# GpSimd's depthwise convolution begins at a later point, with one broadcast multiply for each tap

## The chip, the core and the metric

The kernel runs on one core of a Trainium2 chip. The metric is device time in microseconds (us) for one execution of the whole program: the median over runs. A core has five engines with instruction streams of their own: TensorE (PE; its weight loads are listed as PEld), VectorE (DVE), ScalarE (ACT), GpSimd (POOL) and SyncE (SP), which here only issues DMAs. They meet at semaphores and work on the on-chip memory SBUF; PE writes its results to PSUM.

## What is computed

One step of a two-layer decoder trunk with `D_MODEL` 1024, for a prompt of 256 tokens and for 8 samples of 4 tokens, together 288 columns. Each layer is a half feed-forward block, a mixing block, a cross attention and a second half feed-forward block. The mixing block has one input projection of 24 column tiles that feeds three groups of heads: a convolution, an attention and an RWKV recurrence. The change is in the convolution of the prompt; what its place is tied to belongs to the recurrence's keys:

```python
glu = cols_a[..., :CONV_CH] * jax.nn.sigmoid(cols_a[..., CONV_CH:])
u = jnp.concatenate([hist, glu], axis=1)          # hist: 30 rows, zeros for the prompt
y = lax.conv_general_dilated(u, conv_w[:, None, :], window_strides=(1,), padding='VALID',
                             feature_group_count=CONV_CH) + conv_b    # 31 taps, 256 channels
...
kk = heads(k * k_k)
kk = kk / jnp.maximum(jnp.sqrt(jnp.sum(kk * kk, axis=-1, keepdims=True)), 1e-12)
```

So the prompt's convolution is, for each of 256 channels (two tiles of 128 partitions) and 256 tokens, a sum of 31 products with one weight per channel and tap.

## The kernel before, in words

Activations lie with channels on the partitions and the 288 tokens along the free dimension. Every weight matrix is streamed from memory in slabs; each unit of it (128x1024) is split in two parts, `w_hi` by ScalarE (a cast, L1336) and `w_lo` by VectorE (`split`, which calls `low`, L1837), and TensorE makes three products per piece (L641 to L643). A column tile can start on TensorE only when its unit's `w_lo` is written; there are three such buffers, so unit n+3 is split while tile n is worked on. The order of all instructions is written out by hand, one stream for each engine, and each stream is strictly in order.

In the input projection (tiles 0 to 23) VectorE has, between the splits, the recurrence's preparation in its stream, in this order by line: L1932 and L1934 (token shift of a tile, "shifted"), L1981 to L1990 (decay), L2026, then `key_norms` (L1995 a clamp, L1997 the reciprocal; its semaphore name is `kk_rec`), and behind it, for tiles 15 to 20: one more shift, `conv_samples(1)` (L1970 four times, L1973, L1975), `keys` (L2002 three times, L2006), `bonus` (L2011 three times), `prime` (L2015, L2016, L2018), `keys_and_receptances` (L2021, L2022). Six splits (L1837) stand among them; the last is that of the projection's last unit. Then come a triangular inverse, which goes to and fro between TensorE (L827) and VectorE (L2093 to L2099, then L2106, L2110, L2113 by level), and the rotary embedding (`rope`, L2127 to L2130).

GpSimd runs the prompt's convolution. `products(tap)` writes the weighted, shifted input into `prod`, which has two buffers by tap (tap 0 goes into `ycv` with the bias, L515); L529 adds a tap's products to `ycv`. The products of tap+1 stand ahead of the sum of tap, so that GpSimd's stream is products, sum, products, sum, to tap 30. Behind the convolution GpSimd issues a load (L532) and the layer's stores (L476). Three of ScalarE's selections (L1594) and a sum over channels on TensorE (L1052) wait for the last sum.

Of the kernel before, what the change touches and what calls it, by code (L numbers as in the profile page):

```python
# [9 lines left out]
ALU = mybir.AluOpType  # L10
# [3 lines left out]
P = 128  # L14
DEPTH, D_MODEL, D_FF = 2, 1024, 2816
TP, DEC_BATCH, DEC_SEQ = 256, 8, 4
# [7 lines left out]
TAPS = 31  # L24
# [18 lines left out]
RAW = 6  # L43
# [61 lines left out]
PAR, NPAR = {}, 0  # L105
# [124 lines left out]
def program(nc, x_in, mem_in, stream, small, consts, conv_hist, wkv_in, copies, outs, known=None):  # L230
    (y_out, conv_out, kv_out, shift_out, wkv_p_out, wkv_s_out, memk_out, memv_out) = outs
    known = known or {}
    with ExitStack() as ctx:
# [3 lines left out]
        def sem(name):  # L237
            return ctx.enter_context(nc.semaphore(name))
# [40 lines left out]
        def take(*dims):  # L279
            n = int(np.prod(dims))  # L280
            v = arena[:, top[0]:top[0] + n]
            top[0] += n
            assert top[0] <= ARENA, top[0]
            if len(dims) == 1:
                return v
            names = "abcd"[:len(dims)]
            return v.rearrange(f"p ({' '.join(names)}) -> p {' '.join(names)}",
                               **{k: d for k, d in zip(names[1:], dims[1:])})
# [45 lines left out]
        up = take(2, HIST + TP)  # L334
# [34 lines left out]
        ycv, prod = take(2, T), take(2, 2, T)  # L369
# [50 lines left out]
        def bt(ap):  # L420
            return ap.rearrange("p (b t) -> p b t", t=DEC_SEQ)

        tensor_done, vector_done, scalar_done = sem("tensor_done"), sem("vector_done"), sem("scalar_done")
# [10 lines left out]
        TL, VL, SL, PL = (Line(s, known.get(n)) for s, n in ((tensor_done, "t"), (vector_done, "v"), (scalar_done, "s"),  # L434
                                                             (pool_done, "p")))
# [35 lines left out]
        @block.gpsimd  # L471
        def _(pool):
            n_stores = [0]

            def store(dst, src, name):
                pool.dma_start(dst, src).then_inc(stored, 16)  # L476
                n_stores[0] += 1
                stores[name] = n_stores[0]

            def presum(l, tag, n):  # L480

                for k in range(1, n):
                    pool.wait_ge(scalar_done, SL.value(l, (tag, "sq", k)))
                    if k > 1:
                        pool.wait_ge(pool_done, PL.value(l, (tag, "added", k - 1)))
                    PL.done(nc.gpsimd.tensor_tensor(sq[:, 0, :], sq[:, 0, :], sq[:, k, :], ALU.add), (tag, "added", k))  # L486

            pool.sem_inc(pool_done, PL.tail)
            PL.begin_prologue()
            presum(-1, "next", EARLY)  # L490
            pool.wait_ge(con_landed, 32)
            for l in range(DEPTH):
                n_stores[0] = 0
                PL.begin_layer()

                presum(l, "mix", EARLY)

                pool.wait_ge(vector_done, VL.value(l, ("ffn1", "x", KT - 1)))
                pool.wait_ge(tensor_done, TL.value(l, ("ffn1", "down", 1)))
                pool.dma_start(us4[:, :, :, 0:HIST], conv_hist[l]).then_inc(layer_landed, 16)  # L500


                pool.wait_ge(vector_done, VL.value(l, ("glu", 1)))
                pool.wait_ge(tensor_done, TL.value(l, ("in", "cols", RAW - 1)))
                par = par_all[:, l, :]

                def products(tap):
                    for ch in range(2):
                        w = par[:, PAR["conv_w"] + ch * TAPS + tap:PAR["conv_w"] + ch * TAPS + tap + 1]
                        bias = par[:, PAR["conv_b"] + ch:PAR["conv_b"] + ch + 1]  # L510
                        out = (prod[:, tap % 2, ch, :] if tap else ycv[:, ch, :])[:, 0:TP]
                        if tap:
                            p_ = nc.gpsimd.tensor_scalar(out, up[:, ch, tap:tap + TP], w, None, ALU.mult)  # L513
                        else:
                            p_ = nc.gpsimd.tensor_scalar(out, up[:, ch, tap:tap + TP], w, bias, ALU.mult, ALU.add)  # L515
                        PL.done(p_)
                    PL.done(p_, ("products", tap))

                products(0)
                products(1)  # L520
                for tap in range(1, TAPS):
                    if tap + 1 < TAPS:
                        if tap > 1:
                            pool.wait_ge(pool_done, PL.value(l, ("summed", tap - 1)))
                        products(tap + 1)
                    pool.wait_ge(pool_done, PL.value(l, ("products", tap)))
                    if tap > 1:
                        pool.wait_ge(pool_done, PL.value(l, ("summed", tap - 1)))
                    PL.done(nc.gpsimd.tensor_tensor(ycv[:, :, 0:TP], ycv[:, :, 0:TP], prod[:, tap % 2, :, 0:TP], ALU.add), ("summed", tap))  # L529

                pool.wait_ge(scalar_done, SL.value(l, ("u", 1)))
                pool.dma_start(memx, mem_in).then_inc(mem_landed, 16)  # L532
                store(conv_out[l, :, :, 0:HIST], up[:, :, TP:TP + HIST], "conv_p")
                store(conv_out[l, :, :, HIST:].rearrange("p a (b t) -> p a b t", b=DEC_BATCH)[:, 0],
                      us4[:, 0, :, DEC_SEQ:], "conv_s0")
                store(conv_out[l, :, :, HIST:].rearrange("p a (b t) -> p a b t", b=DEC_BATCH)[:, 1],
                      us4[:, 1, :, DEC_SEQ:], "conv_s1")
                pool.wait_ge(vector_done, VL.value(l, "shift_out"))
                store(shift_out[l], shift_o, "shift")

                pool.wait_ge(vector_done, VL.value(l, "roped"))
                pool.wait_ge(scalar_done, SL.value(l, ("in", IN_TILES - 1)))
                store(kv_out[l], qkv[:, G:3 * G, :], "kv")
                pool.wait_ge(vector_done, VL.value(l, ("state", 1)))
                store(wkv_p_out[l], st, "wkv_p")
                pool.wait_ge(vector_done, VL.value(l, "wkv_s"))
                store(wkv_s_out[l], wkv_s, "wkv_s")
                presum(l, "xattn", PRESUM["xattn"])
                pool.wait_ge(scalar_done, SL.value(l, ("kx", KT - 1)))
                store(memk_out[l], kx, "memk")  # L550
                pool.wait_ge(scalar_done, SL.value(l, ("vx", 7)))
                store(memv_out[l], vx, "memv")
                presum(l, "ffn2", PRESUM["ffn2"])
                PL.begin_tail()
                presum(l, "next", EARLY)
            assert n_stores[0] == NSTORE
            pool.wait_ge(vector_done, VL.value(DEPTH - 1, ("final", "h", KT - 1)))
            pool.dma_start(y_out, h[:]).then_inc(stored, 16)
            pool.wait_ge(stored, 16 * (NSTORE * DEPTH + 1))
# [1963 lines left out]
```

## Time and profile before

| | |
|---|---|
| device time, median of 3 runs | 1712.31 us (1711.0 to 1713.2) |
| the profiled execution: device time | 1711.11 us |
| the profiled execution: span from the first instruction to the last | 1709.3 us |
| busy: PE, DVE, ACT, POOL | 1602.4, 1071.7, 752.4, 288.7 us |
| GpSimd's convolution in layer 0 and in layer 1, on the span's clock | 258.94 to 379.3 us, 1096.88 to 1218.1 us |

The span is what the trace's rows are placed on; 1.8 us of device time lie outside it. The two layers run the same program, layer 1 about 838 us behind layer 0.

### The profile page before, as it was taken

How to read it: one execution, taken by the hardware profiler on the slowest of the kernel's cores; microseconds unless marked ns; L12 is line 12 of the kernel's file. 1: busy time of each engine (PE TensorE's matmuls, PEld its weight loads, DVE VectorE, ACT ScalarE, POOL GpSimd, SP SyncE). 2: the span in 40 equal slices, each digit the busy share in tenths (PEclk: the TensorE clock that was granted, in tenths of full speed). 3: DMA queues.
4: the chain of work that ended last, by engine and by line, in shares of the span. 5: the costliest groups of instructions: out<-in, count | busy, mean ns of one | idle time of the engine just before them, and what ended most of it. 6: DMA issues, size and time to landing. Idle time of an engine off the chain costs nothing.

```text
span 1709.3 us, 32132 instructions
## 1 busy us (share of the span) xinstructions
PE 1602.4 (94%) x13704; PEld 1512.7 (88%) x13704; DVE 1071.7 (63%) x1613; ACT 752.4 (44%) x1292; POOL 288.7 (17%) x250
## 2 busy tenths in 40 slices
PE   6999999899899889999999999998988997999996
PEld 6999998786789769999999999888768885999996
DVE  5776469867563357775577754896575642677744
ACT  5444357325453335443454434662254442544433
POOL 0000009990010010000000000399501000100000
PEclk9999999998999989999999999999889998999998
DMA  6666744204545764455355676431234468444450
GB/s 242 254 243 250 294 139 148 94 23 92 211 137 209 285 256 164 160 172 173 147 185 210 222 288 235 147 124 46 59 124 168 170 227 349 168 170 162 160 172 28
DMA packets 39247, 303.72 MB, mean 178 GB/s; under 512 B 4737, under 2 KB 4897, under 8 KB 6305
## 3 DMA queue, kind: packets, MB, share of 16 engines
q1 hardware_dynamic: 36624, 287.74, 46.5%
q0 software_dynamic: 2192, 12.35, 2.5%
q8 instruction: 109, 1.79, 0.4%
q10 hardware_dynamic: 288, 1.57, 0.3%
q14 instruction: 34, 0.27, 0.0%
HBM read 291.88 MB, written 36.83 MB: 192 GB/s over the span
## 4 chain that ended last, share of the span: by engine, by line
PE 79%; DVE 13%; ACT 4%; DMA 2%; issue 1%; SPq 0%; POOL 0%; DVEq 0%; ACTq 0%
PE bank L641 22%; PE bank L643 21%; PE bank L642 21%; DVE w_lo L1837 3%; PE bank L827 3%; DMA slots<-stream 2%; ACT w_hi L1336 1%; PE bank L1252 1%; PE bank L1288 1%; PE bank L1237 1%; DVE h_mem L1853 1%; PE bank L654 1%; ACT arena L1336 1%; PE bank L791 1%; PE bank L1125 1%
## 5 line engine op out<-in xcount | busy, mean ns | idle before, releaser
L1837 DVE TENSOR_TENSOR w_lo<-slots,w_hi 128x1024 fp32r<-128x1024 f32 x386 | 483.4, 1254 | 351.2 <-ACT w_hi L1336 350.6
L641 PE MATMUL bank<-h_hi,w_hi 128*128 128x288 f32 x1936 | 578.6, 299 | 30.1 <-DVE w_lo L1837 14.2
L642 PE MATMUL bank<-h_lo,w_hi 128*128 128x288 f32 x1936 | 572.4, 296 | 0.0
L643 PE MATMUL bank<-h_hi,w_lo 128*128 128x288 f32 x1936 | 570.4, 295 | 0.0
L1336 ACT CAST w_hi<-slots 128x1024 fp32r<-128x1024 f32 x390 | 406.9, 1045 | 296.9 <-PE bank L643 271.5
L641 PEld LDWEIGHTS bank<-h_hi,w_hi 128*128 128x128 f32 x1936 | 363.9, 188 | 37.9 <-issue 15.0
L643 PEld LDWEIGHTS bank<-h_hi,w_lo 128*128 128x128 f32 x1936 | 365.8, 189 | 0.0
L642 PEld LDWEIGHTS bank<-h_lo,w_hi 128*128 128x128 f32 x1936 | 364.7, 188 | 0.3
L486 POOL TENSOR_TENSOR arena<-arena 128x288 f32<-128x288 f32 x39 | 36.9, 945 | 1043.1 <-ACT arena L1376 618.0
L643 PE MATMUL bank<-hid_hi,w_lo 128*128 128x288 f32 x704 | 207.7, 295 | 0.0
L642 PE MATMUL bank<-hid_lo,w_hi 128*128 128x288 f32 x704 | 207.3, 294 | 0.0
L641 PE MATMUL bank<-hid_hi,w_hi 128*128 128x288 f32 x704 | 207.1, 294 | 0.0
L1336 ACT COPY arena<-bank 128x256 f32<-128x256 f32 (+8 forms) x258 | 86.0, 369 | 258.1 <-PE bank L643 117.1
L513 POOL TENSOR_SCALAR arena<-arena,par_all 128x256 f32<-128x256 f32 x120 | 145.4, 1222 | 5.5
L641 PEld LDWEIGHTS bank<-hid_hi,w_hi 128*128 128x128 f32 x704 | 132.1, 188 | 0.0
L643 PEld LDWEIGHTS bank<-hid_hi,w_lo 128*128 128x128 f32 x704 | 132.1, 188 | 0.0
L642 PEld LDWEIGHTS bank<-hid_lo,w_hi 128*128 128x128 f32 x704 | 132.0, 188 | 0.0
L1405 ACT ACTIVATE arena<-arena 128x288 f32<-128x288 f32 x88 | 39.2, 445 | 196.1 <-DVE arena L1868 196.1
L529 POOL TENSOR_TENSOR arena<-arena 128x512 f32<-128x512 f32 x60 | 87.7, 1461 | 0.3
L1868 DVE TENSOR_TENSOR arena<-bank,rs 128x288 f32<-128x288 f32 x88 | 40.3, 457 | 43.3 <-PE bank L643 43.0
L827 PE MATMUL bank<-arena 64*64 64x64 f32 x1488 | 54.0, 224 | 8.8 <-DVE arena L2098 7.2
L827 PEld LDWEIGHTS bank<-arena 64*64 64x64 f32 x1488 | 51.3, 139 | 11.3 <-DVE arena L2098 7.6
(323 smaller groups left out, 2130.8 us busy)
## 6 DMA issues: line engine op xcount, KB each, us to landing
slots<-stream SPq DMA_DIRECT2D x244, 1024.0 KB, 5.0
out_win3k<-win3k SPq DMA_DIRECT2D x2, 4080.0 KB
out_win3v<-win3v SPq DMA_DIRECT2D x2, 4080.0 KB
out_win2k<-win2k SPq DMA_DIRECT2D x2, 2032.0 KB
out_win2v<-win2v SPq DMA_DIRECT2D x2, 2032.0 KB
con<-consts SPq DMA_DIRECT2D x1, 2340.0 KB, 11.0
arena<-mem_in POOLq DMA_DIRECT2D x2, 1024.0 KB, 5.5
out_memk<-arena POOLq DMA_DIRECT2D x2, 1024.0 KB
```

The source lines that it names most:

```text
L486: PL.done(nc.gpsimd.tensor_tensor(sq[:, 0, :], sq[:, 0, :], sq[:, k, :], ALU.add), (tag, "added", k))
L513: p_ = nc.gpsimd.tensor_scalar(out, up[:, ch, tap:tap + TP], w, None, ALU.mult)
L529: PL.done(nc.gpsimd.tensor_tensor(ycv[:, :, 0:TP], ycv[:, :, 0:TP], prod[:, tap % 2, :, 0:TP], ALU.add), ("summed", tap))
L641: mm(out, lhs[0], rhs[0], start=start, stop=False)
L642: mm(out, lhs[0], rhs[1], start=False, stop=False)
L643: return mm(out, lhs[1], rhs[0], start=False, stop=stop)
L654: i = mm(bank[7][:, 0:n], ones, squares[:, k, 0:n], start=k == 0, stop=k == KT - 1)
L827: i = mm(bank[b][o_, s_], lhs[r_, s_], rhs[r_, s_], start=True, stop=True)
L1336: return SL.done(nc.scalar.copy(out, in_), name)
L1405: SL.done(fn(th[:, t % 2, :], gs[:, t % 2, :], ACT.Tanh, scale=0.5), (tag, "tanh", t))
L1837: D(tt(out, src, hi.bitcast(F32), ALU.subtract), name)
L1868: D(tt(gs[:, t % 2, :], bank[gb][:, 0:T], rs[:], ALU.mult), (tag, "gated", t))
```

## The change

GpSimd's wait ahead of the convolution is changed: it was for the gated input (`("glu", 1)`) and for tile 5 of the projection on TensorE, and is now for `kk_rec`, the reciprocals of `key_norms` on VectorE. And for taps 1 to 30 the two multiplies by a scalar of one channel tile each (128x256) become one multiply of two tensors over both channel tiles (128x2x256), whose second operand is the tap's weight, broadcast along the tokens.

```diff
-                pool.wait_ge(vector_done, VL.value(l, ("glu", 1)))
-                pool.wait_ge(tensor_done, TL.value(l, ("in", "cols", RAW - 1)))
+                pool.wait_ge(vector_done, VL.value(l, "kk_rec"))
                 par = par_all[:, l, :]
 
+                weights = par[:, PAR["conv_w"]:PAR["conv_w"] + 2 * TAPS].rearrange("p (c k) -> p c k", c=2)
+
                 def products(tap):
+                    if tap:
+                        w = weights[:, :, tap:tap + 1].to_broadcast([P, 2, TP])
+                        p_ = nc.gpsimd.tensor_tensor(prod[:, tap % 2, :, 0:TP], up[:, :, tap:tap + TP], w, ALU.mult)
+                        PL.done(p_, ("products", tap))
+                        return
                     for ch in range(2):
-                        w = par[:, PAR["conv_w"] + ch * TAPS + tap:PAR["conv_w"] + ch * TAPS + tap + 1]
                         bias = par[:, PAR["conv_b"] + ch:PAR["conv_b"] + ch + 1]
-                        out = (prod[:, tap % 2, ch, :] if tap else ycv[:, ch, :])[:, 0:TP]
-                        if tap:
-                            p_ = nc.gpsimd.tensor_scalar(out, up[:, ch, tap:tap + TP], w, None, ALU.mult)
-                        else:
-                            p_ = nc.gpsimd.tensor_scalar(out, up[:, ch, tap:tap + TP], w, bias, ALU.mult, ALU.add)
-                        PL.done(p_)
-                    PL.done(p_, ("products", tap))
+                        p_ = nc.gpsimd.tensor_scalar(ycv[:, ch, 0:TP], up[:, ch, 0:TP], weights[:, ch, 0:1], bias, ALU.mult, ALU.add)
+                        PL.done(p_, ("products", 0) if ch else None)
```

On GpSimd, at the start of a layer's convolution (`arena` is the memory in which `up`, `prod` and `ycv` lie, `par_all` holds the weights), the built programs differ so, before with - and the change with +:

```order
 L500 DMA arena<-conv_hist 128x16x30 [waits tensor_done,vector_done]
-L515 TENSOR_SCALAR arena<-arena,par_all 128x256 [waits tensor_done,vector_done]
-L515 TENSOR_SCALAR arena<-arena,par_all 128x256
-L513 TENSOR_SCALAR arena<-arena,par_all 128x256 x4
+L516 TENSOR_SCALAR arena<-arena,par_all 128x256 [waits vector_done]
+L516 TENSOR_SCALAR arena<-arena,par_all 128x256
+L511 TENSOR_TENSOR arena<-arena,par_all 128x2x256 x2
 L529 TENSOR_TENSOR arena<-arena 128x2x256 [waits pool_done]
-L513 TENSOR_SCALAR arena<-arena,par_all 128x256 [waits pool_done]
-L513 TENSOR_SCALAR arena<-arena,par_all 128x256
+L511 TENSOR_TENSOR arena<-arena,par_all 128x2x256 [waits pool_done]
 L529 TENSOR_TENSOR arena<-arena 128x2x256 [waits pool_done]
```

Behind the two instructions of tap 0 the stream held pairs of one-tensor multiplies between two-tensor sums; now it holds two-tensor instructions alone, and the first instruction waits for VectorE at its later place.

VectorE's stream is the same in both programs; this is the place from the clamp and the reciprocal that GpSimd now waits for (`bank` is PSUM, everything else SBUF):

```order
L1995 TENSOR_SCALAR arena<-arena 96x288
L1997 RECIPROCAL arena<-arena 96x288
L1932 SCALAR_TENSOR_TENSOR arena<-arena,par_all 128x256
L1934 SCALAR_TENSOR_TENSOR arena<-arena,par_all 128x32
L1837 TENSOR_TENSOR w_lo<-slots,w_hi 128x1024
L1970 TENSOR_TENSOR arena<-arena,par_all 128x8x31 x4
L1973 TENSOR_REDUCE arena<-arena 128x32
L1975 TENSOR_SCALAR arena<-arena,par_all 128x32
L1837 TENSOR_TENSOR w_lo<-slots,w_hi 128x1024
L2002 SCALAR_TENSOR_TENSOR arena<-arena,par_all,bank 128x288 x3
L2006 TENSOR_TENSOR arena<-arena 128x864
L1837 TENSOR_TENSOR w_lo<-slots,w_hi 128x1024
```

Nothing moved here; what moved is which of these rows GpSimd's convolution runs beside: it started 41 rows of VectorE's stream ahead of the reciprocal, and starts now behind it, the second row here.

## Rows read from the trace of the kernel before

**Rows 1.** The chain that ended last, layer 0: start us, us, what.

```profile
278.98 1.20 DVE arena L1932
...
298.10 1.15 DVE w_lo L1837
...
322.25 0.14 issue
```

**Rows 2.** TensorE's waits, 255 to 330 us: us in total, times, longest.

```profile
PE bank L641 <- DVE w_lo L1837: 3.5, 4, 1.6
PE bank L766 <- DVE arena L1997: 2.6, 1, 2.6
```

**Rows 3.** GpSimd's timeline, layer 0: start us, us, instruction, count, idle before.

```profile
258.94 2.29 POOL L515 TENSOR_SCALAR arena<-arena,par_all 128x256 f32<-128x256 f32 x2 [25.48 <-DVE arena L1949]
261.21 5.50 POOL L513 TENSOR_SCALAR arena<-arena,par_all 128x256 f32<-128x256 f32 x4
...
284.18 1.38 POOL L529 TENSOR_TENSOR arena<-arena 128x512 f32<-128x512 f32 x1
...
365.32 1.82 POOL L513 TENSOR_SCALAR arena<-arena,par_all 128x256 f32<-128x256 f32 x2
367.11 1.27 POOL L529 TENSOR_TENSOR arena<-arena 128x512 f32<-128x512 f32 x1
...
376.58 2.72 POOL L529 TENSOR_TENSOR arena<-arena 128x512 f32<-128x512 f32 x2
```

**Rows 4.** VectorE's timeline, layer 0, two splits beside GpSimd.

```profile
261.89 1.22 DVE L1837 TENSOR_TENSOR w_lo<-slots,w_hi 128x1024 fp32r<-128x1024 f32 x1
...
284.32 2.32 DVE L1837 TENSOR_TENSOR w_lo<-slots,w_hi 128x1024 fp32r<-128x1024 f32 x1
```

**Rows 5.** The chain that ended last, layer 1.

```profile
1131.84 0.23 DVE arena L1995
...
1134.51 1.15 DVE w_lo L1837
...
1149.61 0.98 DVE arena L2016
...
1154.05 2.07 DVE arena L2022
1156.12 1.15 DVE w_lo L1837
```

**Rows 6.** ScalarE's timeline, layer 0 and layer 1: casts of units.

```profile
294.21 1.05 ACT L1336 CAST w_hi<-slots 128x1024 fp32r<-128x1024 f32 x1
...
1132.14 1.06 ACT L1336 CAST w_hi<-slots 128x1024 fp32r<-128x1024 f32 x1
```

**Rows 7.** Timelines of VectorE and of GpSimd at the end of layer 0.

```profile
845.75 3.53 DVE L1802 SCALAR_TENSOR_TENSOR h_lo<-x,par_all,h_hi 128x288 fp32r<-128x288 f32 x4
...
846.19 2.78 POOL L486 TENSOR_TENSOR arena<-arena 128x288 f32<-128x288 f32 x3 [207.18 <-ACT arena L1349]
```

**Rows 8.** VectorE by line, 259 to 380 us: count, busy us, mean ns.

```profile
L2106 DVE TENSOR_TENSOR arena<-arena,con 128x384 f32<-128x384 f32 x8 | 7.5, 939 | 0.0
...
L2098 DVE TENSOR_TENSOR arena<-arena,con 128x384 f32<-128x384 f32 x2 | 2.1, 1066 | 0.1
...
L2094 DVE TENSOR_TENSOR arena<-bank,con 128x384 f32<-128x384 f32 x2 | 1.1, 545 | 0.0
```

**Rows 9.** VectorE's timeline, layer 0: the rotary embedding.

```profile
378.20 1.41 DVE L2130 TENSOR_TENSOR arena<-arena,h_mem 128x288 f32<-128x288 f32 x1
...
380.51 0.46 DVE L2130 TENSOR_TENSOR arena<-arena,h_mem 128x288 f32<-128x288 f32 x1
```

**Rows 10.** ScalarE's timeline, layer 0: the selections that wait for the convolution.

```profile
399.19 1.62 ACT L1594 ACTIVATE arena<-arena,con 32x384 f32<-32x384 f32 x3
```

**Rows 11.** Two stretches of layer 0: busy us of PE, PEld, DVE, ACT, POOL; granted clock.

```profile
290.00:295.00 5.00, 4.99 (x38) 4.75 (x36) 4.97 (x6) 4.97 (x8) 5.00 (x3) 1.00 0.17 70
295.00:300.00 5.00, 2.37 (x10) 1.64 (x11) 4.93 (x6) 2.41 (x5) 4.90 (x4) 0.79 0.60 210
```

## The prediction on record

> **What bounds the kernel now.** I read the chain of work that ended last first, because GpSimd is on it almost nowhere and a change to GpSimd must act through somebody else. In layer 0 the chain from 278.98 us to 322.25 us consists of VectorE's instructions alone, up to the last `w_lo` of the input projection, behind which TensorE starts the last tile [rows 1]. TensorE's waits say the same from the other side: in this stretch it waits for `w_lo` (3.5 us) and for the key norms' reciprocals (2.6 us) [rows 2]. So each us that VectorE gains or loses here is one of the kernel's.
>
> Then GpSimd's own timeline. The convolution runs from 258.94 us to 376.58 + 2.72 = 379.3 us, beside this whole stretch [rows 3]; the first that wait for its last sum start at 399.19 us [rows 10]. It ends 19.9 us early, and its length as such is worth nothing.
>
> What joins the two is seen when both timelines are laid together. A split (L1837, 128x1024) takes 1.22 us at 261.89, beside GpSimd's one-tensor multiplies. The split at 284.32 takes 2.32 us: GpSimd's two-tensor sum had begun at 284.18 and ended at 285.56, and 285.56 plus some 1.1 us is where the split ends [rows 3, 4]. A VectorE instruction with two operands in SBUF thus stands still while a two-tensor GpSimd instruction runs. A full wait costs 2.32 - 1.22 = 1.10 us; in layer 1 L2022 takes 2.07 us where L2016, of the same 128x864 shape, takes 0.98 [rows 5], again 1.09. The clamp and copies within SBUF suffer alike. An instruction with an operand in PSUM does not (L2094, mean 0.55 us beside the same convolution [rows 8]), and the one-tensor multiplies hold VectorE up by a few tenths at most.
>
> **The change part by part.**
>
> *GpSimd's work.* A tap's two multiplies take 1.82 us together where nothing disturbs them, its sum 1.27 [rows 3]. The broadcast multiply has no row. Bounds from the nearest rows: 0.91 (one of the two multiplies) below, 1.82 (what it replaces) above; I take 1.27, the instruction with the same element count and two tensors. With some 0.1 us between instructions a tap goes from about 3.2 to 2.64 us, 30 taps from 95 to 79 us undisturbed. On the path that is worth nothing by itself. What counts is the kind: before, 1.27 of 3.2 us (40%) were of the kind that stops VectorE; afterwards nearly all are.
>
> *The later start, GpSimd's side.* The convolution starts behind the reciprocals, near 294 us. Tap 0 takes 1.9 us, the taps 79, and GpSimd waits in its turn for VectorE, for which I allow some 20: the end is near 395 us. Behind it in the stream are one load and the layer's stores; the readers of the last sum stood at 399.19 [rows 10] and move with everything behind the projection (below, 12 us and more). Nobody waits for it. If the broadcast multiply were twice as long, that cover would be gone (a rival below).
>
> *Relief up to the reciprocals.* From 259 us to there VectorE runs alone. It gains less than its waits, as ScalarE is full there (4.97 of 5 us in 290 to 295 [rows 11]) and hands over the units. The split at 298.10 [rows 1] cannot begin before its cast ends, 294.21 + 1.05 = 295.26: at most 2.84 us. In layer 1: 1134.51 [rows 5] against 1132.14 + 1.06 = 1133.20 [rows 6], 1.31 us. I take both, together 4.15; the floor is nothing.
>
> *The tail of the projection.* From that split to the end of the last one it is 322.25 - 298.10 = 24.15 us in layer 0 [rows 1], and 1156.12 + 1.15 - 1134.51 = 22.76 in layer 1 [rows 5]. Layer 1 holds three full waits here (a split, L2015, L2022; one stands in the rows), so 22.76 - 3 x 1.1 = 19.5 without them, and 18.0 if the small holds by one-tensor multiplies, which I put at 1.5, go too. By the order of VectorE's stream 20 of its 24 instructions here read SBUF twice or are the clamp's kind. What does such an instruction pay when two-tensor GpSimd instructions follow each other without a pause? The end of layer 0 shows it: four L1802 in 3.53 us, 0.88 each, beside three GpSimd sums in 2.78, 0.93 each [rows 7], where an instruction of that 128x288 shape takes 0.46 alone [rows 9]. They take turns, one VectorE instruction to one GpSimd instruction. So each of the 20 waits. I let the first off (beside tap 0), let two of the four short L1970 slip between two GpSimd instructions, and charge L1975 and L2006 half, as they follow 1.2 us of work that doesn't read SBUF twice: 20 - 3 - 1 = 16 waits of 1.1, 17.6 us. The tail becomes 18.0 + 17.6 = 35.6 us. Layer 0: +11.45 - 2.84 = +8.6; layer 1: +12.84 - 1.31 = +11.5. Sum **+20.1 us**. Bounds of the wait: 0.55 (arrival at random, no turn-taking) and 1.27 (the whole instruction, for all 20, on 19.5).
>
> *Behind the projection.* The convolution ran through the triangular inverse before, and still does, denser. Its first level has four held instructions in a layer (L2098 twice, mean 1.07 us against 0.55 for the same shape with a PSUM operand [rows 8]; L2099 alike), so 2.1 us of waits before. Afterwards they stand in pairs behind 1.4 us of PSUM reads, half a wait and a whole one: 2 x 1.65 = 3.3, +1.2. L2106, eight in a layer, waits 0.94 - 0.55 = 0.39 on average now [rows 8], and between 0.6 and 1.1 then, 0.5 more; VectorE has cover for about half under TensorE's products: +2.0. The rotary embedding met the convolution's end in its first rope (L2130: 1.41 against 0.46 us [rows 9]); it will meet it in two or three: +1.5. Together +4.7 a layer, **+9.4 us**; bounds +1.2 and +15 a layer.
>
> *Sum.* 20.1 + 9.4 = 29.5 us. On the profiled execution's 1711.11 us (span 1709.3 and 1.8 around it) that is 1740.6; the median of the runs, 1712.31, lies 1.2 above that execution, which gives **1741.8; I say 1741 us**, 1.7% slower. Low corner: waits of 0.55 give a tail of 18.0 + 8.8 = 26.8, -0.2 and +2.7 in the two layers, with 2 x 1.2 behind: 1717. High corner: 19.5 + 20 x 1.27 = 44.9, less 4.15, with 2 x 15: +69, 1781.
>
> The Trainium skill, "SBUF — State Buffer", section "Who interferes with whom", has an exclusive lock on the port pair that VectorE and GpSimd share, held for a whole instruction, for any GpSimd instruction that reads SBUF against a VectorE instruction with two SBUF inputs. The trace agrees for two-tensor instructions, 1.10 us a wait; for one-tensor multiplies it does not, since the split at 261.89 took 1.22 us. If the rule held for both kinds, VectorE would already be waiting at nearly every instruction, and the first rival's time would follow.
>
> **The rivals.**
>
> *Faster: the waits do not multiply.* If the one-tensor multiplies held VectorE as much as the sums do, or if turn-taking fails for long instructions, the tail keeps its present waits, loses the 1.5 us of small holds in each layer, and the relief remains: -4.15 - 3.0 = -7.2, **1705 us**. It decides where the tail has fewer than (24.15 + 2.84 - 18.0)/1.1 = 8.2 full waits in layer 0 and 5.5 in layer 1, about 7 of 20. For it: relief is sure, and the tail's few two-tensor sums cost little now (3.3 us in layer 1). Against it: rows 7, and the undisturbed split beside four one-tensor multiplies.
>
> *Slower still: the broadcast operand is slow.* At 2.54 us a multiply, a mean wait is 1.7 instead of 1.1: +10 us a layer in the tail. A tap takes 3.9 us, the convolution ends near 430, and the readers at about 399 + 14 wait 15 us or so a layer: 1741 + 50 = **1791 us**. Nothing in the trace shows such a price; the sum has a strided operand too.
>
> *Slower: the clock.* TensorE's pauses in the tail grow from at most 2.6 to 4 or 5 us. After the 2.6 us pause the granted clock fell (0.79 as a mean over 295 to 300, from 1.00 before [rows 11]; its levels are 1.2 and 2.4 GHz). Most of that hides behind VectorE; the last tile does not, and at half speed its 3.2 us (24 products, at 38 in 4.99 us [rows 11]) double: up to +3.2 a layer, **1747 us**.
>
> *No change.* Waits near the break-even above: 1712 us.
>
> **How the numbers follow.** My forecast alone 0.67, with the clock 0.14, slow broadcast 0.06, faster 0.09, no change 0.04. The forecast's waits lie between 0.6 and 1.25, which with 1747 inside gives 1720 to 1758; it leaves out the slow broadcast, the faster case, the unchanged case and little of the corners. A measurement can tell about 0.2% (3.4 us) from no change: faster 0.09, same 0.04, slower 0.87.
>
> **What would show it.** Right: GpSimd's first multiply near 294 and 1132 us; broadcast multiplies of about 1.27 us; splits ahead of it at 1.21 us throughout; behind it most splits and L2015 to L2022 at 2.1 to 2.4 us; the last split ending near 331 us in layer 0. Wrong: splits of 1.2 us beside broadcast multiplies, an end of the tail ahead of 322 us, or TensorE waiting for GpSimd.

## The result, and the profile after

The changed kernel takes 1729.62 us (median; 1728.38 to 1731.74), the kernel before 1711.86 us beside it: a ratio of 1.0104 (95% interval 1.0087 to 1.0122), 17.8 us slower. The direction and the mechanism in the projection were as predicted and the time lies in the stated range of 1720 to 1758 us; the size was not, as 29.5 us of loss were expected. The profiled execution has a span of 1726.6 us, 17.3 above that of before.

From the page of the changed kernel, GpSimd's two groups of the convolution (busy us, mean ns of one, idle before):

```profile
L529 POOL TENSOR_TENSOR arena<-arena 128x512 f32<-128x512 f32 x60 | 90.8, 1513 | 0.3
L511 POOL TENSOR_TENSOR arena<-arena,par_all 128x512 f32<-128x512 f32 x60 | 75.5, 1260 | 4.4
```

The means contain GpSimd's own waits. What the two instructions take undisturbed, and where the convolution stands, is in its timeline in layer 0 (it answers to [rows 3]):

```profile
294.32 2.40 POOL L516 TENSOR_SCALAR arena<-arena,par_all 128x256 f32<-128x256 f32 x2 [60.69 <-DVE arena L1997]
...
333.90 1.04 POOL L511 TENSOR_TENSOR arena<-arena,par_all 128x512 f32<-128x512 f32 x1
334.90 1.27 POOL L529 TENSOR_TENSOR arena<-arena 128x512 f32<-128x512 f32 x1
...
378.25 2.69 POOL L529 TENSOR_TENSOR arena<-arena 128x512 f32<-128x512 f32 x2
```

It starts at 294.32 us, released by L1997, the reciprocal, and ends at 378.25 + 2.69 = 380.9 us, only 1.6 us later than before ([rows 3]: 379.3), although it started 35.4 us later.

The chain that ended last, both layers (start us, us, what):

```profile
295.23 1.23 DVE w_lo L1837
...
302.86 1.21 DVE w_lo L1837
...
315.25 2.05 DVE arena L2015
...
329.27 0.14 issue
...
388.44 0.46 DVE h_mem L2127
...
393.00 0.75 PE bank L911 x2
...
1143.81 1.24 DVE w_lo L1837
...
1177.86 0.14 issue
...
1234.88 0.46 DVE h_mem L2127
...
1239.44 0.75 PE bank L911 x2
...
1244.55 1.07 PE bank L958 x60
```

For the places behind the projection, of which the prediction showed no row, the chain of the kernel before:

```profile
376.94 0.46 DVE h_mem L2127
...
382.86 1.02 PE bank L911 x2
...
1214.09 0.46 DVE h_mem L2127
...
1220.31 1.33 PE bank L911 x2
...
1228.13 1.07 PE bank L958 x60
```

Rows of one place in the two kernels, subtracted, tell how late the changed kernel is there. Ahead of the convolution in layer 1 VectorE's timelines have the same split, before and after:

```profile
1093.68 1.23 DVE L1837 TENSOR_TENSOR w_lo<-slots,w_hi 128x1024 fp32r<-128x1024 f32 x1 [1.79 <-ACT w_hi L1336]
```

```profile
1104.49 1.23 DVE L1837 TENSOR_TENSOR w_lo<-slots,w_hi 128x1024 fp32r<-128x1024 f32 x1 [1.79 <-ACT w_hi L1336]
```

| place | before, us | after, us | late by | step |
|---|---|---|---|---|
| layer 0: split of tile 15 | 298.10 | 295.23 | -2.87 | relief -2.87 |
| end of the last split | 322.25 | 329.27 | +7.02 | tail +9.89 |
| first rope | 376.94 | 388.44 | +11.50 | last tile, first level, inverse +4.48 |
| TensorE behind the ropes | 382.86 | 393.00 | +10.14 | ropes -1.36 |
| layer 1: a split ahead of its convolution | 1093.68 | 1104.49 | +10.81 | rest of layer 0 +0.67 |
| split of tile 15 | 1134.51 | 1143.81 | +9.30 | relief -1.51 |
| end of the last split | 1157.27 | 1177.86 | +20.59 | tail +11.29 |
| first rope | 1214.09 | 1234.88 | +20.79 | last tile, first level, inverse +0.20 |
| TensorE behind the ropes | 1220.31 | 1239.44 | +19.13 | ropes -1.66 |
| L958 | 1228.13 | 1244.55 | +16.42 | TensorE's clock -2.71 |
| end of the span | 1709.3 | 1726.6 | +17.3 | rest +0.9 |

The two tails cost 9.89 + 11.29 = 21.2 us, more than the whole loss; all other steps together give back 3.9. TensorE's waits between 255 and 337 us say so from its side: [rows 2] had 3.5 us for `w_lo` and 2.6 for the reciprocals; now the second is gone and the first is this.

```profile
PE bank L641 <- DVE w_lo L1837: 11.1, 5, 3.0
```

### The profile page after: what moved, and what is told of

Read it like the earlier page. It is cut to its first block, busy times and chain, and to the rows that moved or that the text cites. A ratio compares the mean times of both kernels' runs of the same rounds, so it can differ in the third digit from the quotient of the medians.

```text
span 1726.6 us, 32070 instructions
## 1 busy us (share of the span) xinstructions
PE 1607.8 (93%) x13704; PEld 1518.9 (88%) x13704; DVE 1077.0 (62%) x1613; ACT 752.7 (44%) x1292; POOL 221.9 (13%) x190
## 4 chain that ended last, share of the span: by engine, by line
PE 79%; DVE 12%; ACT 5%; DMA 2%; issue 1%; SPq 0%; POOL 0%; DVEq 0%; ACTq 0%
PE bank L641 22%; PE bank L643 21%; PE bank L642 21%; DVE w_lo L1837 3%; PE bank L827 3%; DMA slots<-stream 2%; ACT w_hi L1336 1%; PE bank L1252 1%; PE bank L1288 1%; PE bank L1237 1%; ACT arena L1336 1%; DVE h_mem L1853 1%; PE bank L654 1%; PE bank L791 1%; PE bank L1125 1%
## 5 line engine op out<-in xcount | busy, mean ns | idle before, releaser
L511 POOL TENSOR_TENSOR arena<-arena,par_all 128x512 f32<-128x512 f32 x60 | 75.5, 1260 | 4.4
L827 PE MATMUL bank<-arena 64*64 64x64 f32 x1488 | 56.0, 229 | 6.8 <-DVE arena L2098 6.3
L827 PEld LDWEIGHTS bank<-arena 64*64 64x64 f32 x1488 | 53.5, 144 | 8.9 <-DVE arena L2098 6.7
```

The source lines that it names most:

```text
L511: p_ = nc.gpsimd.tensor_tensor(prod[:, tap % 2, :, 0:TP], up[:, :, tap:tap + TP], w, ALU.mult)
L827: i = mm(bank[b][o_, s_], lhs[r_, s_], rhs[r_, s_], start=True, stop=True)
```

## The experiments

Two of them separate the two halves of the change; the rest test what the wait depends on, what a later place costs behind the projection, and where the convolution would best stand. Each was timed beside the kernel before.

**The later start with the old multiplies.**

```diff
-                pool.wait_ge(vector_done, VL.value(l, ("glu", 1)))
-                pool.wait_ge(tensor_done, TL.value(l, ("in", "cols", RAW - 1)))
+                pool.wait_ge(vector_done, VL.value(l, "kk_rec"))
```

> The later start alone, with the two one-tensor multiplies per tap kept. Theory (VectorE waits a whole two-tensor GpSimd instruction each time, so the broadcast form is the loss and the later place a gain): the split that begins at 298.10 us before begins near 295.2, and from it to the end of the projection's last split it takes about 24 us in layer 0, as before, not 34. GpSimd's taps take 3.2 us each, so that the convolution ends near 400 us and may make TensorE wait some 0 to 6 us a layer for its last sum; the time is between 1706 and 1720 us. Rival (the later place is the loss, whatever the form: the same GpSimd work is pressed beside the tail and the inverse, which are on the chain): tail near 34 us, time near 1729 us.

Measured: 1720.01 us, ratio 1.005 (1.0036 to 1.0064). The tail takes 22.2 us in both layers (split of tile 15 at 294.87 us, end of the last split at 317.05), 0.6 to 2 us less than before, as the theory has it and not as the rival. The time is at the upper edge of the expectation, and the trace says why. ScalarE's longest wait from 385 to 420 us, TensorE's from 395 to 420 us:

```profile
ACT arena L1593 <- POOL arena L528: 9.3, 1, 9.3
```

```profile
PE bank L1020 <- ACT arena L1335: 9.8, 1, 9.8
```

The selections wait for the last sum, and TensorE for the selections: GpSimd has become the bound. How it got so late is in its timeline:

```profile
302.59 3.75 POOL L512 TENSOR_SCALAR arena<-arena,par_all 128x256 f32<-128x256 f32 x2
...
308.59 4.81 POOL L512 TENSOR_SCALAR arena<-arena,par_all 128x256 f32<-128x256 f32 x2
...
403.22 2.67 POOL L528 TENSOR_TENSOR arena<-arena 128x512 f32<-128x512 f32 x2
```

In the tail a pair of one-tensor multiplies takes 3.75 and 4.81 us where 1.82 is undisturbed [rows 3]; the six splits beside them have a mean of 1.216 us, so these multiplies don't hold the splits; it is the multiplies that are stretched. What the tail still takes above the 18.6 us without any convolution beside it (measured below, "Behind the tail") is mostly the price of the sums. The convolution ends at 403.22 + 2.67 = 405.9 us.

**The same without the last six taps.**

```diff
+                KEPT = 25
...
-                for tap in range(1, TAPS):
-                    if tap + 1 < TAPS:
+                for tap in range(1, KEPT):
+                    if tap + 1 < KEPT:
```

> The later start with one-tensor multiplies, with taps 25 to 30 left out of the convolution (25 taps of 31 are computed). In the trace of that kernel with all taps ScalarE waits 9.3 us in layer 0 for the last sum, which ends at 405.89 us, and TensorE 9.8 us for ScalarE behind it. Theory (that wait alone makes the kernel slower than the one before; the later start as such is a gain): without six taps of 3.3 us the last sum ends near 386 us, nobody waits for it, and the 9 to 10 us of both layers are gone: 1700 to 1704 us. Rival (the later start costs elsewhere too, by the clock or in the inverse): above 1708 us.

Measured: 1699.74 us, ratio 0.9925 (0.991 to 0.9939), 0.3 us below what the theory gave. The last sum ends at 384.8 us, ScalarE waits for GpSimd no longer, and 20.3 us are gone, 10.1 a layer against the 9.3 to 9.8 of the waits. The gain could also come from the six missing taps as such. It doesn't: in the run with all taps TensorE's piece behind the selections (L1020, L1021 in the kernel before) begins at 407.96 us, behind its wait of 9.8; without that wait it would begin 3.2 us ahead of the kernel before (401.40), nearly as early as here (397.90). So the later start by itself gains as long as the last sum comes in time, and what took the gain away is the last sum.

**The broadcast multiply with the old start.**

```diff
-                pool.wait_ge(vector_done, VL.value(l, "kk_rec"))
+                pool.wait_ge(vector_done, VL.value(l, ("glu", 1)))
+                pool.wait_ge(tensor_done, TL.value(l, ("in", "cols", RAW - 1)))
```

(against the changed kernel)

> The broadcast multiply alone, with the start left where it was. Theory: between 259 us and the reciprocals nearly every held VectorE instruction now waits (28 or so of them, 1 us each, of which ScalarE's casts cover a part), and the tail is held almost to its end: the last split of layer 0 ends 20 to 27 us later than before, while the ropes behind it run free (the convolution ends near 350 us, ahead of them) and give back some 4 us: 1745 to 1758 us, slower than both kernels. Rival (the place is the loss, the form costs nothing): 1712 us, with the splits at the density of waits of before.

Measured: 1761.06 us, ratio 1.0291 (1.0269 to 1.0313): the theory's direction, 3 us beyond its range. The last split of layer 0 ends at 349.7 us, 27.5 us later than before, just above the 20 to 27 expected. TensorE's waits from 255 to 352 us:

```profile
PE bank L642 <- DVE w_lo L1838: 18.5, 10, 4.5
PE bank L767 <- DVE arena L1998: 5.2, 1, 5.2
```

23.7 us, against 3.5 + 2.6 before [rows 2]. The broadcast form without the later start is the worst of all; in the change the later place hides a part of what the form costs. In VectorE's timeline one sees who waits:

```profile
265.57 1.02 DVE L1935 SCALAR_TENSOR_TENSOR arena<-arena,par_all 128x32 f32<-128x32 f32 x1
266.52 1.21 DVE L1838 TENSOR_TENSOR w_lo<-slots,w_hi 128x1024 fp32r<-128x1024 f32 x1
267.65 1.51 DVE L1933 SCALAR_TENSOR_TENSOR arena<-arena,par_all 128x256 f32<-128x256 f32 x1
```

The short L1935 (128x32) takes 1.02 us where 0.24 is its time beside no convolution, and L1933 1.51 instead of 0.48: both wait. The split between them does not; 1.21 us is its time alone.

**Behind the tail.**

```diff
-                pool.wait_ge(vector_done, VL.value(l, "kk_rec"))
+                pool.wait_ge(vector_done, VL.value(l, "k_and_r"))
```

(against the changed kernel)

> The change, but the convolution begins behind the last instruction ahead of the projection's last split. Theory: the tail runs free, 18 us from the split of tile 15 to the end of the last, so the last split of layer 0 ends near 313 us, 9 us ahead of before and 16 ahead of the change; layer 1 gains 6 on before. The convolution then ends near 392 us and meets the first level (2 us a layer) and all four ropes (12 instructions, half of them held for 1 us, 6 us a layer with the slower clock behind them): 1705 to 1718 us, at least 10 below the change. Rival (the later the place, the dearer, since the inverse is on the chain too): over 1729 us.

Measured: 1710.47 us, ratio 0.9992 (0.9981 to 1.0003): in the expected range, as the kernel before, and 19 us below the changed one. This trace has the tail without GpSimd. VectorE by line with its shapes, 295 to 330 us, three groups of the changed kernel (us busy, mean ns):

```profile
L1837 DVE TENSOR_TENSOR w_lo<-slots,w_hi 128x1024 fp32r<-128x1024 f32 x6 | 10.9, 1816 | 0.1
...
L2011 DVE SCALAR_TENSOR_TENSOR arena<-arena,par_all 128x288 f32<-128x288 f32 x3 | 4.1, 1422 | 0.0
...
L2015 DVE SCALAR_TENSOR_TENSOR arena<-arena 128x864 f32<-128x864 f32 x1 | 2.1, 2124 | 0.0
```

and the same groups where the convolution begins behind the tail:

```profile
L1837 DVE TENSOR_TENSOR w_lo<-slots,w_hi 128x1024 fp32r<-128x1024 f32 x6 | 7.3, 1220 | 0.3 <-ACT w_hi L1336 0.3
...
L2011 DVE SCALAR_TENSOR_TENSOR arena<-arena,par_all 128x288 f32<-128x288 f32 x3 | 1.4, 513 | 0.0
...
L2015 DVE SCALAR_TENSOR_TENSOR arena<-arena 128x864 f32<-128x864 f32 x1 | 1.1, 1051 | 0.0
```

The tail is 18.6 us in both layers (295.17 to 313.75 in layer 0) against 34.0. The difference lies in 17 instructions: four of the six splits (3.6 us), three of the four L1970 (2.8; the first waits 0.08), the three L2011 (2.7), the six of 128x864 (5.5) and L1975 (0.7); 15.3 us, 0.90 each. TensorE's waits for `w_lo` fall to 0.8 us here, and the chain from 294.86 to 318.14 us consists of its pieces alone: it, and no longer VectorE, sets the pace. What is won is lost again behind it. Against the kernel before, 8.5 us are won at the end of the last split; 4.4 are left at the first rope, 2.4 behind the ropes, and none at the split ahead of layer 1's convolution (1094.16 against 1093.68). The chain at the ropes:

```profile
372.55 0.46 DVE h_mem L2127
...
380.49 1.33 PE bank L911 x2
```

The ropes take 380.49 - 372.55 = 7.9 us where the changed kernel needs 393.00 - 388.44 = 4.6, and TensorE's first piece behind them 1.33 instead of 0.75, at a granted clock of 0.57 over 380 to 388 us, and 1.00 over 393 to 398 us in the changed kernel.

**Instructions of half the length.**

```diff
-                        w = weights[:, :, tap:tap + 1].to_broadcast([P, 2, TP])
-                        p_ = nc.gpsimd.tensor_tensor(prod[:, tap % 2, :, 0:TP], up[:, :, tap:tap + TP], w, ALU.mult)
-                        PL.done(p_, ("products", tap))
+                        for ch in range(2):
+                            w = weights[:, ch, tap:tap + 1].to_broadcast([P, TP])
+                            p_ = nc.gpsimd.tensor_tensor(prod[:, tap % 2, ch, 0:TP], up[:, ch, tap:tap + TP], w, ALU.mult)
+                            PL.done(p_, ("products", tap) if ch else None)
...
-                    PL.done(nc.gpsimd.tensor_tensor(ycv[:, :, 0:TP], ycv[:, :, 0:TP], prod[:, tap % 2, :, 0:TP], ALU.add), ("summed", tap))
+                    for ch in range(2):
+                        s_ = nc.gpsimd.tensor_tensor(ycv[:, ch, 0:TP], ycv[:, ch, 0:TP], prod[:, tap % 2, ch, 0:TP], ALU.add)
+                        PL.done(s_, ("summed", tap) if ch else None)
```

> The change, with each broadcast multiply and each sum of taps 1 to 30 made as two instructions, one for each channel tile (128x256), the same work in instructions of half the length. Theory (VectorE waits in turn for one GpSimd instruction): a wait falls from 0.9 to 1.1 us to about 0.5 to 0.6, the tail of layer 0 from 34.0 to 27 or 28 us, the time to about 1716 us. Rival (the two share the memory's ports in proportion to the work that they do, so the length of an instruction is nothing): the tail stays near 34 us and the time at 1729 us or above, since the convolution gets longer.

Measured: 1711.85 us, ratio 1.0004 (0.9993 to 1.0016): the whole loss of the change is gone with the same work on GpSimd, and the convolution is longer (to 393.0 us). The tail is 25.9 us in both layers: 7.3 us of waits instead of 15.4, half as much, and 1 to 2 us below what was expected; the time is 4 us below. VectorE by line with its shapes, 295 to 330 us:

```profile
L1840 DVE TENSOR_TENSOR w_lo<-slots,w_hi 128x1024 fp32r<-128x1024 f32 x6 | 9.4, 1573 | 0.1
...
L2018 DVE SCALAR_TENSOR_TENSOR arena<-arena 128x864 f32<-128x864 f32 x1 | 1.5, 1458 | 0.0
```

L2018 here is L2015 there: a wait of 1.458 - 1.051 = 0.41 us instead of 1.07. The wait goes by the length of one GpSimd instruction, so a share of the memory's rate, the rival, is out. The Trainium skill, "SBUF — State Buffer", section "Who interferes with whom", has the lock held for the whole instruction and the other engine blocked, not slowed; this run agrees. With one-tensor multiplies the traces agree only in part: beside them the splits' mean is 1.216 us, so those never wait, and it is GpSimd that is stretched (3.75 and 4.81 us a pair).

**Without the convolution.**

```diff
-                for tap in range(1, TAPS):
...
-                    PL.done(nc.gpsimd.tensor_tensor(ycv[:, :, 0:TP], ycv[:, :, 0:TP], prod[:, tap % 2, :, 0:TP], ALU.add), ("summed", tap))
+                pool.wait_ge(pool_done, PL.value(l, ("products", 1)))
+                PL.done(nc.gpsimd.tensor_tensor(ycv[:, :, 0:TP], ycv[:, :, 0:TP], prod[:, 1, :, 0:TP], ALU.add), ("summed", TAPS - 1))
```

> The change with taps 2 to 30 left out: the convolution is tap 0 and tap 1 alone, five GpSimd instructions. It shows what all holds by GpSimd cost, and the tail without them. Theory: a tail of 18.6 us plus one or two waits (tap 0, the one broadcast multiply and the sum stand beside its beginning), so about 20 us in both layers; first level 11.1 us behind the last split, ropes 4.5 us, TensorE at full speed behind them: 12 to 14 us a layer below the kernel before, 1684 to 1690 us. Rival (the loss of the change lies elsewhere, in the place of GpSimd's wait, in its DMAs or in TensorE's clock): above 1700 us.

Measured: 1691.52 us, ratio 0.9888 (0.9874 to 0.9901), 1.5 us above the theory's range and far from the rival. The tail is 20.6 us, the ropes 4.6 us. So taps 2 to 30 on GpSimd cost the kernel before about 1712.14 - 1691.52 = 20.6 us (the start is the later one here), and the changed kernel 1729.62 - 1691.52 = 38.

**A pause in the tail.** To the kernel before one wait is added; all multiplies stay one-tensor:

```diff
                 for tap in range(1, TAPS):
+                    if tap == 7:
+                        pool.wait_ge(vector_done, VL.value(l, "k_and_r"))
                     if tap + 1 < TAPS:
```

> The kernel before with one wait added: in the loop over the taps, at tap 7, GpSimd waits for the receptances (the last instruction ahead of the projection's last split). All multiplies stay one-tensor. Theory: the six sums ahead of the pause stand beside work that ScalarE's casts cover, the tail runs free (18.6 us), the last split of layer 0 ends 7 to 8 us earlier than before and that of layer 1 4 to 5; first level as before; the convolution ends near 394 us, so it meets the ropes with sums only and its last sum is read just in time: 1697 to 1705 us. Rival (GpSimd gets the bound, as in the late start with one-tensor multiplies): 1710 to 1720 us, TensorE waiting for the last sum.

Measured: 1699.84 us, ratio 0.993 (0.9919 to 0.9942): faster than both kernels. GpSimd's timeline around the pause and at the end:

```profile
288.57 1.33 POOL L531 TENSOR_TENSOR arena<-arena 128x512 f32<-128x512 f32 x1
313.98 2.73 POOL L513 TENSOR_SCALAR arena<-arena,par_all 128x256 f32<-128x256 f32 x2 [24.09 <-DVE arena L2024]
...
389.92 2.68 POOL L531 TENSOR_TENSOR arena<-arena 128x512 f32<-128x512 f32 x2
```

and VectorE's at the ends of the tail:

```profile
296.44 1.21 DVE L1839 TENSOR_TENSOR w_lo<-slots,w_hi 128x1024 fp32r<-128x1024 f32 x1
...
313.80 1.22 DVE L1839 TENSOR_TENSOR w_lo<-slots,w_hi 128x1024 fp32r<-128x1024 f32 x1
```

The tail is free, 313.80 + 1.22 - 296.44 = 18.6 us; the last sum ends at 392.6 us, and ScalarE waits for none.

**The pause with the broadcast multiply behind it**, at tap 7 and at tap 9:

```diff
+                weights = par[:, PAR["conv_w"]:PAR["conv_w"] + 2 * TAPS].rearrange("p (c k) -> p c k", c=2)
...
                 def products(tap):
+                    if tap > 7:
+                        w = weights[:, :, tap:tap + 1].to_broadcast([P, 2, TP])
+                        p_ = nc.gpsimd.tensor_tensor(prod[:, tap % 2, :, 0:TP], up[:, :, tap:tap + TP], w, ALU.mult)
+                        PL.done(p_, ("products", tap))
+                        return
```

> As the kernel with the pause at tap 7, but the taps from 8 on are made with the broadcast multiply. Theory: the same tail; first level 1.3 us and inverse some 2 us longer in layer 0 through denser holds; the convolution ends near 374 us, among the ropes, of which two are held: 1698 to 1704 us. Rival (a two-tensor multiply costs only in the tail, so behind it the shorter convolution is pure gain): below 1697 us.

> As that, with the pause two taps later (at tap 9, broadcast multiplies from tap 10): two more sums run ahead of the pause, one of them beside the beginning of the tail. Theory: tail and relief 1 to 3 us worse in layer 0 and the like in layer 1, but the convolution ends near 369 us, ahead of the ropes, which run in 4.5 us with TensorE at full speed behind them, 3 to 4 us a layer better: 1695 to 1702 us. Rival (ropes and clock give nothing): 1702 to 1708 us, above the kernel with the pause at tap 7.

Measured: 1702.45 us, ratio 0.9944 (0.9932 to 0.9957), and 1703.16 us, ratio 0.9952 (0.9937 to 0.9966). The first is where the theory had it, the second 1 us above, in its rival's range; the two cannot be told from each other, so they don't decide between the expectation and the rival on two taps more or less. The rival of the first, below 1697 us, is out. In both the ropes run free (4.6 us; the convolution ends at 373.2 and 369.4 us), and both are no better than the pause with one-tensor multiplies, which meets the ropes: what the shorter convolution gives at the ropes it pays in the first level and the inverse (from the last split to the first rope 59.1 us in layer 0 with the pause at tap 7, 55.1 with one-tensor multiplies). Of the 4.0 us between them 1.5 lie in the first level, and 2.5 in the inverse's first 84 products on TensorE, which run at a granted clock of 0.50 (328.4 to 334.1 us) against 1.00 (327.4 to 330.6 us).

## Why the prediction was right, and where its size was off

- **What bounds the kernel.** Right: the loss stands in the two tails, on VectorE's chain, and TensorE waits there for `w_lo`, 11.1 us in layer 0.
- **GpSimd's start and the broadcast multiply.** The start was as said in layer 0 (294.32 us). In layer 1 it is 1142.91, not the 1132 that was named as a sign: that left out the lateness which the same forecast gave to layer 0. The multiply was mis-sized: 1.04 us undisturbed, not the 1.27 of a sum. A tap takes 2.35 us (372.56 to 374.91) instead of 2.64, and with some 14 us of waits, not the 20 allowed for, the convolution ends at 380.9 us, not near 395.
- **Relief.** -2.87 and -1.51 us, against -2.84 and -1.31: by ScalarE's casts, as argued.
- **The tail.** 34.0 us in both layers, against 35.6. The free tail is 18.6 (18.0 was worked out), and 17 instructions wait, not 16, three of the four L1970 among them; but a wait is 0.90 us and not 1.10, since some stand behind the shorter multiply (0.84 for three of the four splits held, 1.06 for the one behind a sum). That 34.0 came so near 35.6 owes something to luck: a free tail and a count set too low made up for part of a wait set too high. The first split went free, as assumed; so did the second (302.86 us: 1.21), which was charged and follows a short instruction. Relief and tail together made 16.8 us, against 20.1.
- **Behind the projection: the step that failed.** It was put at +9.4 us, and measures +0.5: 17.3 less 16.8. Layer 0: +4.48 - 1.36 + 0.67 = +3.8. Layer 1: +0.20 - 1.66 - 2.71 + 0.9 = -3.3. The chain takes the stretch from the last split to the ropes apart: the first level begins at L2093, the inverse's products at L827, and from L801 to the first rope both kernels take 22.9 us. Layer 0, before and then after:

```profile
328.81 0.56 DVE arena L2093
...
334.50 2.31 PE bank L827 x72
...
354.04 0.81 PE bank L801 x6
```

```profile
337.20 0.56 DVE arena L2093
...
344.29 4.10 PE bank L827 x72
...
365.54 0.80 PE bank L801 x6
```

The first level was right: charged +1.2 a layer, it takes 7.1 us instead of 5.7, +1.4 (+1.5 in layer 1). The inverse was wrong. It was charged +2.0 a layer for longer waits of L2106, and they got shorter; this line, VectorE from 329 to 381 us in the changed kernel, has 629 ns where [rows 8] has 939:

```profile
L2106 DVE TENSOR_TENSOR arena<-arena,con 128x384 f32<-128x384 f32 x8 | 5.0, 629 | 0.0
```

From L827 to L801 it is +1.7 us in layer 0 and -1.3 in layer 1. In layer 0 TensorE's clock is more than all of it: the first 84 products take 5.6 us instead of 3.2, at a granted clock of 0.52 over 344.3 to 349.8 us against 1.00 over 334.5 to 337.7; in layer 1 the clock is low there in both kernels (0.51 before, 0.57 after). The ropes were wrong too: they were expected to meet the convolution's end in two or three. They met none: they had moved by 11.5 us and the convolution's end by 1.6. They gained 1.4 and 1.7 us where they were charged 1.5 a layer. At the later start behind the tail, where they do meet it, they take 7.9 us: the mechanism was right, its place wrong, through the multiply's price.
- **The clock.** The rival charged it to the last tile alone; the inverse of layer 0 pays as well (above). In the changed kernel that tile takes 4.80 us in layer 0 (329.41 to 334.21) against 3.42 before (322.39 to 325.81), 1.4 us more, at a granted clock of 0.66 over 329 to 334 us against 1.00 over 322 to 326 us; in layer 1 it takes 3.43 in both. Not foreseen was what it gives back: with the ropes 1.7 us shorter, TensorE is at its upper level, 2.4 GHz, behind them in layer 1. The windows of the pieces L911 to L958, before and then after (the columns are those of [rows 11], with the granted clock third from the end):

```profile
1220.00:1228.00 8.00, 7.69 (x44) 5.94 (x44) 3.64 (x9) 0.00 (x0) 2.29 (x4) 0.61 1.01 192
```

```profile
1239.00:1245.00 6.00, 5.56 (x76) 4.46 (x78) 4.12 (x10) 0.42 (x1) 3.46 (x5) 1.00 1.02 230
```

Up to L958 they take 1228.13 - 1220.31 = 7.82 us before, mostly at the lower level of 1.2 GHz, and 1244.55 - 1239.44 = 5.11 after. In layer 0 the ropes and the pieces up to L958 gain 2.9 us together (389.53 before, 398.11 after), of which 1.8 are lost again by 410 us (L1021 at 401.40 and 411.80). Over the 5 us behind the ropes the granted clock is 1.00 in all ten places, of five kernels, where the ropes run free at 4.6 us (both layers of the changed kernel, of the old start with the broadcast multiply, without the convolution, and of the two pauses with it). Where the ropes are held it is lower, 0.50 to 0.71, in seven of twelve places and 1.00 in five: in the run with instructions of half the length the ropes take 6.1 us and the clock stays at 1.00 in both layers. So the length of the ropes alone doesn't decide it, and what does was not tested.
- **The rivals.** That the waits don't multiply, that the operand is slow and that nothing changes are all out, by the tail and by the 1.04 us. Of the 4.5 us by which the stretch between last split and ropes got longer in layer 0, the last tile's clock has 1.4, the first level 1.4 and the inverse 1.7; in layer 1 it is 0, 1.5 and -1.3. What stays open is why L2106 waits less beside denser GpSimd work, and why layer 1's inverse gained.

## What to carry to other kernels

An engine that is off the critical path is to be judged by what its instructions do to the others, not by its busy time: GpSimd's busy time fell by 67 us (288.7 to 221.9), and the kernel got slower, because nearly every instruction of its convolution was now of the kind that VectorE waits for. If such work must run beside a chain of VectorE instructions, shorter instructions or one-tensor forms cost the chain less, and a pause over the stretch where VectorE is alone on the chain gave 12 us, although the convolution then ended 13 us later. A work that moves later has two ends to look at: who it now stands beside, and whether its last result is still in time. Of a change that makes two moves at once, each is to be tried alone, and their effects don't add up: here the multiply alone cost 50 us, the later start alone 9 (by the wait for the last sum), and both together 18.

## What was unexpected of the hardware

A GpSimd multiply of two tensors with a broadcast operand took 1.04 us for 128x512, less than a sum of that shape (1.27) and much less than two one-tensor multiplies of half the size (1.82). The holds between the engines are lopsided: one-tensor GpSimd multiplies left the splits at 1.22 us and were stretched themselves, from 1.82 to as much as 4.81 us a pair. A VectorE instruction waits some 0.2 us less than the GpSimd instruction lasts undisturbed (0.85 at 1.04, 1.07 at 1.27), and one that follows a very short VectorE instruction, which has itself waited, may not wait at all (the split at 302.86 us).
